# The last gate chunk of tiles 2 and 3 moves behind the output projection of tiles 0 and 1

## The diff under test

Units 16 to 21 are new: the three gate groups of the last weight chunk (c = 7) of tile 2, then of tile 3. They come out of the gates stage. The output projection of tiles 2 and 3 is then units 22 to 37, and all later units have a number 6 higher. The table entries of tiles 0 and 1 ahead of the feed-forward keep their numbers; those of `mix` and `f1` of tiles 2 and 3 and all later ones move by 6, except the reciprocal roots of `mix` 2 and 3, which go from 26 and 34 to 40 and 48. The squares of y get a table of their own: those of tiles 0 and 1 stay with their units, those of tiles 2 and 3 stand 8 units behind. y of tile 0 and of tile 1 is put into parts of M and Y that the late gates don't use, so the x load of tile 3 comes later on the queue, behind the residual of tile 0, and that of tile 2 behind the residual of tile 1. The odd ones of the first 24 units of the feed-forward have another buffer for their relu, in M.

```diff
-U_F1 = (32, 112)
-U_F2 = (96, 176)
-U_QKV = (192, 204)
-U_END = 216
-RES_AT = {("mix", 0): (11, 1), ("mix", 1): (19, 1), ("mix", 2): (35, .75), ("mix", 3): (46, .75),
-          ("ff", 0): (113, .75), ("ff", 1): (124, .75), ("ff", 2): (193, 1), ("ff", 3): (201, 1)}
-SQX_AT = {("f1", 0): (12, 1), ("f1", 1): (21, 1), ("f1", 2): (36, .75), ("f1", 3): (48, .75),
-          ("p1", 0): (114, .75), ("p1", 1): (127, .75), ("p1", 2): (194, 1), ("p1", 3): (205, 1)}
-STAT_AT = {("f1", 0): 20, ("f1", 1): 29, ("f1", 2): 47, ("f1", 3): 59,
-           ("p1", 0): 125, ("p1", 1): 138, ("p1", 2): 203, ("p1", 3): 213}
-RSTD_AT = {("mix", 0): 10, ("mix", 1): 18, ("mix", 2): 26, ("mix", 3): 34,
-           ("f1", 0): 21, ("f1", 1): 30, ("f1", 2): 48, ("f1", 3): 60,
-           ("f4", 0): 112, ("f4", 1): 115, ("f4", 2): 192, ("f4", 3): 194,
-           ("p1", 0): 126, ("p1", 1): 139, ("p1", 2): 204, ("p1", 3): 214}
-MULT_AT = {("f1", 0): (27, 2), ("f1", 1): (31, 2), ("f1", 2): (56, 1.25), ("f1", 3): (62, 1.25),
-           ("p1", 0): (134, 1.25), ("p1", 1): (140, 1.25), ("p1", 2): (209, 2), ("p1", 3): (215, 8)}
-MODU_AT = {("f1", 0): (28, 2), ("f1", 1): (32, 2), ("f1", 2): (57, 1.25), ("f1", 3): (63, 1.25),
-           ("p1", 0): (135, 1.25), ("p1", 1): (141, 1.25), ("p1", 2): (210, 2)}
-
-SQX_START = {("p1", 1): (192, 2), ("p1", 2): (200, 2), ("p1", 3): (207, 2)}
-STAT_START = {("p1", 1): 197, ("p1", 2): 205, ("p1", 3): 212}
-RSTD_START = {("p1", 1): 198, ("p1", 2): 206, ("p1", 3): 213}
-MULT_START = {("p1", 1): (198, 4), ("p1", 2): (206, 4), ("p1", 3): (213, 4)}
-MODU_START = {("p1", 1): (199, 3), ("p1", 2): (206, 3)}
+
+U_GATE = 16
+U_OUT = 22
+U_F1 = (38, 118)
+U_F2 = (102, 182)
+U_QKV = (198, 210)
+U_END = 222
+RES_AT = {("mix", 0): (11, 1), ("mix", 1): (19, 1), ("mix", 2): (41, .75), ("mix", 3): (52, .75),
+          ("ff", 0): (119, .75), ("ff", 1): (130, .75), ("ff", 2): (199, 1), ("ff", 3): (207, 1)}
+SQY_AT = {("mix", 0): (0, 1), ("mix", 1): (8, 1), ("mix", 2): (30, 1), ("mix", 3): (38, 1)}
+SQX_AT = {("f1", 0): (12, 1), ("f1", 1): (21, 1), ("f1", 2): (42, .75), ("f1", 3): (54, .75),
+          ("p1", 0): (120, .75), ("p1", 1): (133, .75), ("p1", 2): (200, 1), ("p1", 3): (211, 1)}
+STAT_AT = {("f1", 0): 20, ("f1", 1): 29, ("f1", 2): 53, ("f1", 3): 65,
+           ("p1", 0): 131, ("p1", 1): 144, ("p1", 2): 209, ("p1", 3): 219}
+RSTD_AT = {("mix", 0): 10, ("mix", 1): 18, ("mix", 2): 40, ("mix", 3): 48,
+           ("f1", 0): 21, ("f1", 1): 30, ("f1", 2): 54, ("f1", 3): 66,
+           ("f4", 0): 118, ("f4", 1): 121, ("f4", 2): 198, ("f4", 3): 200,
+           ("p1", 0): 132, ("p1", 1): 145, ("p1", 2): 210, ("p1", 3): 220}
+MULT_AT = {("f1", 0): (27, 2), ("f1", 1): (31, 2), ("f1", 2): (62, 1.25), ("f1", 3): (68, 1.25),
+           ("p1", 0): (140, 1.25), ("p1", 1): (146, 1.25), ("p1", 2): (215, 2), ("p1", 3): (221, 8)}
+MODU_AT = {("f1", 0): (28, 2), ("f1", 1): (32, 2), ("f1", 2): (63, 1.25), ("f1", 3): (69, 1.25),
+           ("p1", 0): (141, 1.25), ("p1", 1): (147, 1.25), ("p1", 2): (216, 2)}
+
+SQX_START = {("p1", 1): (198, 2), ("p1", 2): (206, 2), ("p1", 3): (213, 2)}
+STAT_START = {("p1", 1): 203, ("p1", 2): 211, ("p1", 3): 218}
+RSTD_START = {("p1", 1): 204, ("p1", 2): 212, ("p1", 3): 219}
+MULT_START = {("p1", 1): (204, 4), ("p1", 2): (212, 4), ("p1", 3): (219, 4)}
+MODU_START = {("p1", 1): (205, 3), ("p1", 2): (212, 3)}
...
+def out_of(u):
+
+    v = u if u < U_GATE else u - U_OUT + 16
+    return v // 8, v % 8
+
+
+def late_gate_of(u):
+
+    return 2 + (u - U_GATE) // 3, (u - U_GATE) % 3
...
-    if 2 <= u < 34:
-        return "mix", (u - 2) // 8, (u - 2) % 8
+    for mix in chunks_at(SQY_AT, u - 2):
+        return mix
...
+        LATE_RELU = 24
+
+        def relu_of(hf, i):
+
+
+            return relus[2] if hf == 0 and i < LATE_RELU and i % 2 else relus[i % 2]
...
-        def y_of(what, t):
-            return ysl[:, t % 2, :, :]
+        y0 = view(M, 48 * K1, 16 * K1, F32).rearrange("p (k t) -> p k t", k=KD)
+        y1 = (view(M, 0, 8 * K1, F32).rearrange("p (k t) -> p k t", k=4),
+              view(Y, 16 * K1, 8 * K1, F32).rearrange("p (k t) -> p k t", k=4))
+
+        def y_of(what, t, k):
+
+
+            if what == "mix" and t == 0:
+                return y0[:, k, :]
+            if what == "mix" and t == 1:
+                return y1[k // 4][:, k % 4, :]
+            return ysl[:, t % 2, k, :]
+
+        def out_place(e, l, t):
+
+
+            if t == 2:
+                e.wait_ge(merged_ready.sem, merged_ready[l, KD - 1, NT - 1])
+            else:
+                e.wait_ge(x_ready.sem, x_ready[l, "mix", 1, KD - 1])
...
-                b = 6 + t % 2 if what == "f4" else 5 + t % 2
+                b = 6 + t % 2 if what == "f4" else (5, 6, 6, 7)[t]
...
+            def gates(l):
+                for c in range(KD):
+                    for t in range(NT if c < KD - 1 else 2):
+                        for b in range(3):
+                            gate(l, c, t, b, 8)
...
-                    if u < 32:
-                        out_unit(l, u // 8, u % 8)
+                    if U_GATE <= u < U_OUT:
+                        t, b = late_gate_of(u)
+                        gate(l, KD - 1, t, b, 5)
+                    elif u < U_F1[0]:
+                        out_unit(l, *out_of(u))
...
-                        e.wait_ge(*banks.filled(("g", nl, KD - 1, NT - 1, 2)))
+                        e.wait_ge(*banks.filled(("g", nl, KD - 1, 1 if t < 2 else 3, 2)))
...
             def out_unit(l, t, c):
                 if c % 2 == 1:
-                    if (t, c) == (0, 1):
-                        e.wait_ge(merged_ready.sem, merged_ready[l, KD - 1, NT - 1])
-                    if t >= 2:
-                        e.wait_ge(x_ready.sem, x_ready[l, "mix", t - 2, c])
-                    evict(("y", l, t, c), y_of("mix", t)[:, c, :])
-                square_y(l, "mix", t, c)
+                    if t >= 2 and c == 1:
+                        out_place(e, l, t)
+                    evict(("y", l, t, c), y_of("mix", t, c))
 
...
+                    for what, t, k in chunks_at(SQY_AT, u):
+                        if l >= 0:
+                            square_y(l, what, t, k)
...
                 e.wait_ge(*banks.filled(("o", l, 3, 7)))
-                load(3, mx3, src[3], (l, "mix"))
                 e.wait_ge(column_ready.sem, column_ready[first_of[l] + len(GATE_MODS[l]) - 1, 3])
                 load(0, xsl[:, 0, :, :], src[0], (l, "mix"))
                 load(1, xsl[:, 1, :, :], src[1], (l, "mix"))
+
+                e.wait_ge(x_ready.sem, x_ready[l, "mix", 0, KD - 1])
+                load(3, mx3, src[3], (l, "mix"))
+                e.wait_ge(x_ready.sem, x_ready[l, "mix", 1, KD - 1])
                 e.wait_ge(*banks.filled(("b", l, KD - 1, NT - 1, 0)))
```

More of the change, by code:

```diff
@@ L348, in build_nc @@
         relus = (bias_sb[:].rearrange("p g h j -> p (g h j)"),
-                 sqy[:, 0:2, :].rearrange("p n t -> p (n t)").bitcast(F32))
+                 sqy[:, 0:2, :].rearrange("p n t -> p (n t)").bitcast(F32), view(M, 46 * K1, 2 * K1, F32))
+        LATE_RELU = 24
+        def relu_of(hf, i):
+            return relus[2] if hf == 0 and i < LATE_RELU and i % 2 else relus[i % 2]
         def aT(kc, tl):
@@ L450, in tables @@
                 return every
-            last = {**RES_AT, ("ff", 2): (190, 8)}, SQX_AT, STAT_AT, {**RSTD_AT, ("f4", 2): 190}, MULT_AT, MODU_AT
+            last = {**RES_AT, ("ff", 2): (196, 8)}, SQX_AT, STAT_AT, {**RSTD_AT, ("f4", 2): 196}, MULT_AT, MODU_AT
             return tuple({key: at for key, at in table.items()
@@ L628, in attention, with gate @@
                     pass
-            def gates(l, c):
+            def gate(l, c, t, b, of):
                 s = ring_slot(("p4", l, c))
[L632 to L652, removed]
@@ new lines, in gate @@
+                out, full = next_bank(("g", l, c, t, b), of)
+                for k in range(KD):
+                    mm = e.matmul(out[:], lhsT=k8(s)[:, k, b * 128:(b + 1) * 128], rhs=H[:, t, k, :],
+                                  start=k == 0, stop=k == KD - 1)
+                mm.then_inc(full, 1)
+                out, full = next_bank(("b", l, c, t, b), of)
+                if c == 0 and b == 0:
+                    if t < 2:
+                        e.wait_ge(att_ready.sem, att_ready[l, t, 3])
+                    else:
+                        e.wait_ge(*banks.released(("o", l, t, 7)))
@@ new lines, in gate @@
+                if c == 0 and b == 1:
+                    e.wait_ge(*banks.released(("pool", l, 1, t)))
+                    e.wait_ge(*banks.released(("p2", l, 1, t, 3)))
+                k0, k1 = BR_RANGE[b]
+                for k in range(k0, k1):
+                    src = qT[:, t, k, :] if k < 4 else brBC[:, t, k - 4, :]
+                    mm = e.matmul(out[:], lhsT=k8(s)[:, k, 384:512], rhs=src, start=k == k0, stop=k == k1 - 1)
+                mm.then_inc(full, 1)
+            def gates(l):
[3 more added lines that the diff above has]
```

(98 more changed lines are left out.)

## The computation

```python
def hybrid_layer(x, c, ...):
    ...
    gates = jax.nn.sigmoid(gl).reshape(b, s, N_BRANCH, d)
    ...
    merged = gates[:, :, 0] * (br_a @ wa) + gates[:, :, 1] * (br_b @ wb) + gates[:, :, 2] * (br_c @ wc)
    y = merged @ w_out
    x = x + gate_m[:, None] * rmsnorm(y, g_mix_post)

    h2 = rmsnorm(x, g_ff_pre) * (1.0 + scale_f[:, None]) + shift_f[:, None]
    y2 = jnp.square(jax.nn.relu(h2 @ w_ff1)) @ w_ff2
    return x + gate_f[:, None] * rmsnorm(y2, g_ff_post)
```

## Baseline

| what | value |
|---|---|
| median time of 3 runs | 2183.5 us |
| profiled execution, its own time | 2180.42 us |
| its span on the slowest core (all 8: 2172.4 to 2178.9) | 2178.9 us |
| mean granted TensorE clock | 0.987 to 0.988 |
| TensorE matmul busy | 2046.6 us, 94% |
| VectorE busy | 1139.6 us, 52% |
| ScalarE busy | 1042.2 us, 48% |
| GpSimd busy | 273.8 us, 13% |
| share of TensorE in the chain of waits that ended last | 83% |
| first feed-forward matmul (line 671) | 452.5 us busy, 24.7 us idle before it |

### One profiled run, no edit

The page is one execution under the profiler, slowest core; times in us unless marked ns, Lnnn a source line. Parts: engine busy times, 40 slices in busy tenths (PEclk is TensorE's granted clock), DMA queues, the critical chain, the costliest instruction groups (busy, mean ns, idle before and its releaser), DMA issues.

```text
span 2178.9 us, 30918 instructions; the slowest of 8 cores (2172.4 to 2178.9 us)
## 1 busy us (share of the span) xinstructions
PE 2046.6 (94%) x9833; PEld 950.2 (44%) x10032; DVE 1139.6 (52%) x1637; ACT 1042.2 (48%) x1783; POOL 273.8 (13%) x270
## 2 busy tenths in 40 slices
PE   1889999999989999999998999999999899999995
PEld 0444444444434444444444444444444344444442
DVE  4466765877468500651047776666756661045203
ACT  2678996222376511452137899722227552133211
POOL 4002131111000010001120112211100001100110
PEclk9999999999999999999999999999999899999998
DMA  9507025886624787687750422285751467769772
GB/s 160 146 1 59 1 21 94 111 115 97 155 39 83 112 77 78 116 181 77 72 97 40 40 21 20 59 110 76 96 155 20 94 110 74 73 112 197 78 78 77
DMA packets 274666, 186.40 MB, mean 86 GB/s; under 512 B 219856, under 2 KB 262992, under 8 KB 267984
## 3 DMA queue, kind: packets, MB, share of 16 engines
q0 software_dynamic: 265360, 123.91, 48.5%
q1 hardware_dynamic: 9152, 60.50, 8.1%
HBM read 283.12 MB, written 25.17 MB: 141 GB/s over the span
## 4 chain that ended last, share of the span: by engine, by line
PE 83%; DVE 5%; DMA 4%; ACT 3%; issue 3%; POOL 0%; DVEq 0%; ACTq 0%; SPq 0%; POOLq 0%
PE ps L682 20%; PE ps L671 19%; PE ps L636 15%; PE ps L612 5%; PE ps L546 5%; PE ps L651 5%; PE ps L597 5%; PE ps L536 3%; PE ps L660 3%; DMA ring<-w_in 2%; PE ps L512 2%; ACT H L811 1%; DMA ring<-w_ff 1%; DVE xr L1184 1%; DVE Y L1090 1%
## 5 line engine op out<-in xcount | busy, mean ns | idle before, releaser
L671 PE MATMUL ps<-H,ring 128*128 128x512 bf16 x2006 | 452.5, 385 | 24.7 <-ACT H L811 21.1
L682 PE MATMUL ps<-M,ring 128*128 128x512 bf16 x2007 | 449.3, 379 | 2.3
L863 ACT ACTIVATE X<-ps,bias_sb 128x512 bf16<-128x512 f32 (+3 forms) x640 | 366.2, 628 | 36.5 <-PE ps L597 16.0
L636 PE MATMUL ps<-H,ring 128*128 128x512 bf16 x1506 | 360.0, 379 | 2.1 <-ACT Y L953 0.5
L671 PEld LDWEIGHTS ps<-H,ring 128*128 128x128 bf16 x2048 | 202.4, 99 | 272.5 <-issue 37.8
L682 PEld LDWEIGHTS ps<-M,ring 128*128 128x128 bf16 x2048 | 200.4, 98 | 241.7
L953 ACT ACTIVATE Y<-ps 128x512 f32<-128x512 f32 x192 | 114.0, 597 | 312.2 <-PE ps L636 312.2
L1333 DVE TENSOR_TENSOR M<-bias_sb 128x512 bf16<-128x512 f32 x128 | 88.4, 691 | 320.7 <-ACT bias_sb L974 320.5
L818 ACT ACTIVATE Y<-ps 128x512 f32<-128x512 f32 x112 | 66.4, 593 | 378.9 <-PE ps L682 371.3
L612 PE MATMUL ps<-X,M 128*128 128x512 bf16 (+3 forms) x634 | 219.8, 347 | 14.3 <-ACT X L863 8.5
L636 PEld LDWEIGHTS ps<-H,ring 128*128 128x128 bf16 x1536 | 150.1, 98 | 181.7 <-issue 1.0
(11 more groups left out here) (130 smaller groups left out, 2166.1 us busy)
## 6 DMA issues: line engine op xcount, KB each, us to landing
ring<-w_ff POOLq DMA_DIRECT2D x64, 1024.0 KB, 10.9
X<-w_ada POOLq DMA_DIRECT2D x20, 1024.0 KB, 8.6
ring<-w_in POOLq DMA_DIRECT2D x64, 256.0 KB, 8.3
xmix<-M SPq DMA_DIRECT2D x4, 2048.0 KB, 11.0
xff<-X SPq DMA_DIRECT2D x4, 2048.0 KB, 6.8
X<-xmix SPq DMA_DIRECT2D x4, 2048.0 KB, 12.9
ring<-w_in POOLq DMA_DIRECT2D x6, 1024.0 KB, 22.4
X<-xT SPq DMA_DIRECT2D x4, 1024.0 KB, 12.2
```

Source lines behind the costliest of these rows:

```text
L636: mm = e.matmul(out[:], lhsT=k8(s)[:, k, b * 128:(b + 1) * 128], rhs=H[:, t, k, :], start=k == 0, stop=k == KD - 1)
L671: mm = e.matmul(out[:], lhsT=k8(s)[:, k, cc * 128:(cc + 1) * 128], rhs=H[:, hf * 2 + tl, k, :], start=k == 0, stop=k == KD - 1)
L682: mm = e.matmul(out[:], lhsT=k32(s)[:, kc, :], rhs=aT(kc, tl), start=kc == 0, stop=kc == 31)
L863: e.activation(out=PT[:, n % 8, off:TT], in_=ps[n % 3][:, off:TT], func=AF.Exp, bias=bias_sb[:, g, h, j:j + 1], scale=0.125).then_inc(bank ...
```

## On the chip

New time over old: 0.9887, so faster.

The changed kernel takes 2159.44 us (median) against 2183.84 us of the kernel before in the same comparison, a ratio of 0.9887 with a 95% interval of 0.9869 to 0.9904. It is 24.4 us faster. Each median is over four executions, of which one was in a slower state of the chip (2531.85 us, one die at a granted clock of about 0.83, and 2569.45 us); without these the medians are 2158.68 and 2183.50 us, 24.8 us apart. The forecast was 2155 us, 2148 to 2167.

A forecast was written before the change was run, and what follows sets the result against it. TensorE was taken to bound the kernel where the change acts, standing still before each layer's first feed-forward matmul. The sum was 2183.5 - 31 (waits and clock) + 4 (small waits) = 2156, stated as 2155 us, range 2148 to 2167.

The forecast's parts named there:

- the slow clock behind them: First feed-forward, behind both waits for H: 2.4 us lost behind layer 1's second wait, the first estimated to cost as much.
- four waits for H: Head of the first feed-forward matmul, two waits of about 6.5 and 4 us each layer, 21.1 us in all, should go.
- 31 us together: Waits for H and slow clock at the first feed-forward: about 15.5 us a layer, 31 in both, to be won.
- two lags: H chain of tiles 0 and 1 before the feed-forward: 13.8 us more against a lag of 6 to 7, both waits go.
- 13.8 us: Six gate units of needed TensorE work, about 13.8 us, moved in front of the output projection of tiles 2 and 3.
- 1 to 3 us a layer of small waits: Around units 30 to 37, busy ScalarE makes y statistics wait for squares; with table loads 1 to 3 us a layer.
- a shift of eight matmuls: Eight statistics matmuls move behind the start of the feed-forward, at no cost in sum.
- The table loads: ScalarE: sigmoids among Ln and Exp add table loads of 1.28 us, within the 1 to 3 us a layer of cost.
- the 4 us that I said would come back: Small waits around units 30 to 37, for squares and table loads, leaving the clock alone: 4 us added in the sum.
- weights and x tiles land in 9 to 11 us: Loads of weights and x tiles still land well ahead, at 9 to 11 us each.

## Looking back

### Why the prediction was right, and where its reasons were not

**The main cause.** The kernel became 24.4 us faster, 2159.4 us against 2183.8, because TensorE no longer stands still in front of the first feed-forward matmul of each layer for H of tiles 0 and 1. The waits were 20.4 us, and the slow clock behind them about 7 us more; about 2.3 us near the change and 1.7 us in layer 1's attention came back. It took both halves of the change. By the traces, in the stretches around the change, the moved gates alone (squares of y left in their units) won 11.6 us, the late squares alone (gates left in their stage) 4.8 us, and both together 25.1 us (by the median times 9.9, 6.3 and 24.4 us, the last on another chip).

**The waits and the clock: right in kind, the clock sized from one core.** The prediction said that four waits for H, 21 us in all, and the slow clock behind them would go, 31 us together. The waits went, on every core: 20.4 to 20.5 us on six of the eight, 21.1 on two, of which the slowest is one. The clock was the mis-sized term. I took it as 4.9 us a layer from the slowest core, whose first feed-forward stretch took 123.6 us; the median core's took 121.9. After the change it takes 116.1, with 8 statistics matmuls (1.7 us) more in it, so the clock cost 121.9 - (116.1 - 1.7) - 4.0 of the second wait = 3.5 us a layer. Together 6.2 + 4.0 + 3.5 = 13.7 us a layer, 27.4 us in all instead of 31. For the core that it was read from the term was right: there the clock cost 123.6 - (116.1 - 1.7) - 4.0 = 5.2 us in layer 0, and the core's span fell by 28.0 us, from 2178.9 to 2150.9. But the time is that of the slowest core, and after the change another core is the slowest, at 2156.8 us.

**The cause of the second wait: missed.** I read the two waits of a layer as two lags, each to be covered by work. By the rows the second came for the most part from the first: the modulates of tile 1 stand behind the first relu in ScalarE's program, and that relu needs the matmuls that wait for tile 0. ScalarE stood idle for 3.92 us there in the kernel before, and for 3.91 us with the squares late and the gates in place, where the second wait was 5.35 us. With only tile 3's gates moved, 6.9 us of TensorE work instead of 13.8, both waits were gone and the kernel took 2158.8 us. So 13.8 us was twice what was needed. That run also put three of the four modulate pairs of tile 1 ahead of the first relu, so it isn't shown that covering the first wait would do without this. The Trainium skill, Perfetto Trace Analysis, section Tensor Engine Instruction (MATMUL, LD_WEIGHTS), says that ScalarE and VectorE work strictly in the order of their queue; the trace agrees, with the 3.91 us.

**The late squares: given no part in the gain.** The prediction named squares only as a cost, 1 to 3 us a layer of small waits, and took their move for a shift of eight matmuls. The size of the cost was right: the y statistics wait 2.5 us in the whole changed kernel, 1.2 us more than before, and the x statistics 0.8 to 0.9 us in each layer, about 0.4 us more. But it was small only because of the move. With the gates moved and the squares in place the y statistics waited 14.2 us in 13 waits, and the kernel took 2170.9 us. There a square waited 1.49 us for VectorE's copy, the copy stood behind a multiply that waited for modulates, and the modulates stood behind the square; two units took 6.1 us instead of 4.35 with the same operations. The step that failed was to add up ScalarE's busy time and not to follow who waits for whom.

**The table loads.** Forecast as part of the same cost. They came, 1.28 us each, four more in each layer, in a stretch where ScalarE still had idle time (12.5 of 16 us busy from 598 to 614 us). The longest wait of a statistics matmul near the change, 0.84 us against 0.45 before, is for a square of x that stands behind such a load. The Trainium skill, ScalarE: Activation LUTs, section What ACT_TABLE_LOAD costs, gives 1283 ns for the load and about 1380 ns for a drain with it; the trace agrees on the load (1283 ns mean) and no row here shows the drain. No run took them out, so their price is not separated from the 2 us of small waits that the change added.

**Something else came back, outside the stretch that I looked at.** The moved gates turn among five banks of PSUM instead of eight, and that shifts the bank of every later group. In layer 1 the first attention logits now need the bank that ScalarE's last q eviction still holds: a wait of 4.1 us on all cores, 1.7 us net. With one line that puts the banks back the wait was gone, and one execution, on another chip, took 2155.8 us. So of the 4 us that I said would come back, about 2.3 came where I said (27.4 - 25.1) and 1.7 elsewhere. The forecast was 4.4 us too fast, and the clock term makes 31 - 27.4 = 3.6 us of that.

**Open.** Why the stretches around the change gained 1.1 us more with the banks put back was not followed; the gates and the first output units then have other banks than in either kernel. The new places of y and the later loads of x were not tried alone. The prediction had weights and x tiles land in 9 to 11 us; the x loads of the mixer took 12.9 us before and 14.4 us after, and no wait for one appears in the changed kernel.

### What to carry to other kernels

Work that another stage needs anyway, put between a producer chain and the matmul that waits for it, is worth the wait and the clock behind it; measure the dose from the first wait, and look in the producer engine's own program for what stands behind the consumer of that wait, since a second wait may be its echo. Where three engines pass small tiles around in one unit, follow the ring of waits, not the busy times: moving the one operation that reads a fresh result to a later unit can be worth as much as removing it. After any change in the number of groups that rotate through PSUM banks, compare the waits of far stages, too.

### What the runs showed of the hardware

Idle time in short gaps left TensorE's clock alone, and one longer wait didn't. With the gates moved and the squares in place, two stretches of 5 us had TensorE busy for 3.11 and 3.20 us only, in gaps of at most 1.6 us, and the granted clock stayed at 1.00. With the squares late alone, one wait of 2.75 us was followed by matmuls at the lower level, 0.43 us from weight load to weight load, and a granted clock of 0.74 in the next 5 us. These rows don't separate the length of a wait from the idle time around it: in the 5 us with that wait TensorE was busy for 2.25 us. That lower level is 1.2 GHz, where the granted clock of the 5 us behind the second wait reads 0.53. The Trainium skill, TensorE: Matmul & The Clock Gate, section Part 1: The HAM clock gate (the "warmup" mystery), has half rate as the lower state; these rows agree with it.

The cost of the clock differed between cores of the same run: the same feed-forward stretch with the same waits took 121.6 to 123.6 us over the eight cores before the change, and 116.1 us on all of them after it.
